# Masked keys of a stick-breaking attention: from TensorE products to a GpSimd multiplication

## The edit

The mask products and their operands are dropped; `scores` now signals after the logits. GpSimd multiplies, in `taken`, the 128 keys around the diagonal of each tile by a table of zeros and ones, between ScalarE's sigmoid and VectorE's scan; `kept` is left unmasked. GpSimd also makes the rounded copy `yB_hi` of the first seven pairs, and its split of the second half of the next layer's weights, `split_lo(D_OUTB, 1)`, now comes after that loop.

```diff
-            copy(bandbf[:, 0, :], ident)
-            copy(bandbf[:, 1, :], C("band")).then_inc(bf_ready, 1)
...
# GpSimd
+            def mask(r):
+                pool.wait_ge(taken_done, r + 1)
+                for i, at in round_tiles(r):
+                    keys = of_round(taken, r)[:, :, at + 128 * i:at + 128 * i + 128]
+                    last = pool.tensor_tensor(keys, keys, C("earlier").unsqueeze(1).broadcast_to([128, 2, 128]), ALU.mult)
+                last.then_inc(masked, 1)
             split_lo(D_OUTB, 0)
+            for r in range(ROUNDS + 2):
+                if r < ROUNDS:
+                    mask(r)
+                if r >= YB + 2 and (r - YB - 2) % 3 == 0:
+                    kt = (r - YB - 2) // 3
+                    pool.wait_ge(yb_done, kt + 1)
+                    pool.tensor_copy(yB_hi[:, kt, :], ybt[:, kt % 2, :]).then_inc(ybhi_done, 1)
             split_lo(D_OUTB, 1)
# ScalarE
-                if r >= YB + 1 and (r - YB - 1) % 3 == 0:
-                    yb_hi((r - YB - 1) // 3)
# VectorE, scans(r)
-                dve.wait_ge(taken_done, r + 1)
+                dve.wait_ge(masked, r + 1)
# TensorE, scores(r)
-                        mm(logits(r)[:, e, at:at + 128 * i + 128], qTb[side(e), kt, 128 * i:128 * i + 128],
+                        last = mm(logits(r)[:, e, at:at + 128 * i + 128], qTb[side(e), kt, 128 * i:128 * i + 128],
                            kTb[side(e), kt, 0:128 * i + 128], start=at == 0, stop=True, skip_group_check=True)
-                for i, at in round_tiles(r):
-                    for e in range(2):
-                        last = mm(logits(r)[:, e, at + 128 * i:at + 128 * i + 128], bandbf[:, 1, :], bandbf[:, 0, :],
-                                  start=False, stop=True, skip_group_check=True)
                 last.then_inc(scores_full, 1)
```

More of the change, by code:

```diff
@@ L31 @@
 _at = 0
-for _name, _n in (("ident", 128), ("band", 128), ("eps", 1), ("first32", 1), ("ones", 128), ("onesbd", 128), ("tri", 128), ("half0", 128), ("half1", 128),
+for _name, _n in (("ident", 128), ("earlier", 128), ("eps", 1), ("first32", 1), ("ones", 128), ("onesbd", 128), ("tri", 128), ("half0", 128), ("half1", 128),
                   ("decmask", 64), ("m1t", 64), ("id64", 64), ("lev", 32 * len(LEVELS)), ("negtri", 128), ("negones", 128), ("swap", 128),
@@ L66, in constants @@
     put("negones", -1.0)
-    put("band", np.where(p < c, 0.0, -BIG))
+    put("earlier", p > c)
     put("swap", (p + CH) % 128 == c)
@@ L129, in mixer_stack @@
         gt = sb("gt", [128, 16, 32])
-        bandbf = sb("bandbf", [128, 2, 128], BF16)
         nmx = sb("nmx", [128, 2, 4, HS])
@@ L426, in mixer_stack @@
         picks_ready, last_silu = sem("picks_ready"), sem("last_silu")
-        cz_done = sem("cz_done")
+        cz_done, masked = sem("cz_done"), sem("masked")
         v_moved = [sem(f"v_moved{s}") for s in range(2)]
@@ L1767, in gained @@
                     STT(dst(j), dst(j), gain(j), rbuf[:, (g + j) % 2, :], ALU.mult, ALU.mult).then_inc(kqn_done, 1)
-            dve.wait_ge(bf_ready, 3)
+            dve.wait_ge(bf_ready, 2)
             for b in range(2):
@@ L2674, in _ @@
             pe.wait_ge(kqn_done, 16)
-            pe.wait_ge(bf_ready, 1)
             def scores(r):
```

## The program it belongs to

```python
for blk in range(T // Q_BLOCK):                     # 4 tiles of 128 queries
    s0 = blk * Q_BLOCK; end = s0 + Q_BLOCK
    logits = einsum("bhtd,bhsd->bhts", q[:, :, s0:end], k[:, :, :end]) * Dh ** -0.5
    mask = s_idx[None, :] < t_idx[:, None]          # only keys before the query
    log_keep = where(mask, log_sigmoid(-logits), 0.0)
    after = sum(log_keep, -1, keepdims=True) - cumsum(log_keep, -1)
    wts = where(mask, exp(log_sigmoid(logits) + after), 0.0)
    outs.append(einsum("bhts,bhsd->bhtd", wts, v[:, :, :end]))
o = o * silu(z)
return o @ w_out
```

## The kernel as it stood

| | before |
|---|---|
| median of 3 runs | 1159.59 us (1159.42 to 1159.63) |
| the profiled execution's own time | 1159.38 us |
| its span in the profile | 1157.6 us |
| PE busy | 1114.9 us (96%) |
| DVE, ACT, POOL busy | 516.1, 514.7, 371.1 us |
| PE busy from 640 to 652 us | 11.93 of 12 us |
| DVE, ACT, POOL busy there | 10.52, 10.12, 0.00 us |
| PE's share of the chain that ended last | 83% |

### One profiled run, no edit

How to read it: one execution, slowest core, us unless ns; L and a number is a source line. 1 busy time by engine, 2 the same in 40 slices (tenths; PEclk the granted TensorE clock), 3 DMA queues, 4 the chain that set the end, 5 groups by cost and what they waited for, 6 DMA issues and landing times.

```text
span 1157.6 us, 20420 instructions
## 1 busy us (share of the span) xinstructions
PE 1114.9 (96%) x8466; PEld 879.9 (76%) x8466; DVE 516.1 (45%) x938; ACT 514.7 (44%) x907; POOL 371.1 (32%) x148
## 2 busy tenths in 40 slices
PE   5999999989999999999999999999999999999998
PEld 3688886767768889777776668888877777678767
DVE  4575553455543366242234882853013332331562
ACT  5223226753335534453365883433335434753530
POOL 0134342232246341434334001333343213433260
PEclk7999999999999999999999999999999999999999
DMA  9822331276751132234522101322232322224201
GB/s 315 261 69 83 109 100 46 73 256 210 231 185 38 38 109 64 83 98 139 128 73 73 38 1 37 109 86 79 91 102 59 107 80 72 75 79 156 97 1 73
DMA packets 103004, 119.32 MB, mean 103 GB/s; under 512 B 4679, under 2 KB 89207, under 8 KB 102791
## 3 DMA queue, kind: packets, MB, share of 16 engines
q1 hardware_dynamic: 99054, 115.08, 31.4%
q10 hardware_dynamic: 3864, 3.01, 0.9%
HBM read 110.75 MB, written 2.10 MB: 97 GB/s over the span
## 4 chain that ended last, share of the span: by engine, by line
PE 83%; ACT 6%; DVE 5%; issue 3%; DMA 1%; ACTq 1%; SPq 0%; POOL 0%; DVEq 0%
PE ps L2079 43%; PE ps L2876 4%; PE ps L2125 2%; PE ps L2472 2%; PE ps L2686 2%; PE ps L2721 2%; PE ps L2498 2%; PE ps L2163 1%; PE ps L2704 1%; PE ps L2220 1%; PE ps L2243 1%; PE ps L2296 1%; PE ps L2842 1%; PE ps L2829 1%; DMA ada_a<-in_w_ada_dram 1%
## 5 line engine op out<-in xcount | busy, mean ns | idle before, releaser
L615 POOL TENSOR_TENSOR wlo<-raw,whi 128x2048 fp32r<-128x2048 f32 x53 | 245.3, 4629 | 525.6 <-ACT whi L781 513.1
L781 ACT ACTIVATE whi<-raw 128x2048 fp32r<-128x2048 f32 x52 | 99.3, 1912 | 191.7 <-PE ps L2079 152.6
L621 POOL TENSOR_TENSOR wlo<-raw,whi 128x2048 fp32r<-128x2048 f32 x10 | 46.4, 4639 | 112.0 <-ACT whi L870 63.5
L1809 DVE TENSOR_TENSOR_SCAN taken<-kept,taken 128x255 f32<-128x255 f32 (+2 forms) x64 | 51.2, 852 | 21.4 <-ACT taken L1200 21.4
L1290 ACT ACTIVATE p<-sc,nmx 128x256 f32<-128x256 f32 x64 | 32.0, 501 | 45.9 <-PE ps L2829 44.7
L1906 DVE CUSTOM_DVE_ANT_0 sc<-ps,biast 128x256 f32<-128x256 f32 (+1 forms) x64 | 22.4, 393 | 65.7 <-PE ps L2818 36.8
L870 ACT ACTIVATE whi<-raw 128x2048 fp32r<-128x2048 f32 x11 | 21.1, 1917 | 63.2 <-PE ps L2079 63.2
L2079 PE MATMUL ps<-hC_hi,whi 128*128 128x512 f32 x184 | 47.0, 397 | 0.8 <-POOL wlo L615 0.8
L2079 PE MATMUL ps<-hC_lo,whi 128*128 128x512 f32 x184 | 45.5, 390 | 0.0
L2079 PE MATMUL ps<-hC_hi,wlo 128*128 128x512 f32 x184 | 45.4, 389 | 0.0
L2079 PEld LDWEIGHTS ps<-hC_hi,whi 128*128 128x128 f32 x184 | 33.7, 188 | 14.8 <-issue 6.4
(11 more groups left out here) (504 smaller groups left out, 2641.9 us busy)
## 6 DMA issues: line engine op xcount, KB each, us to landing
raw<-in_w_in_dram SPq DMA_DIRECT2D x24, 1024.0 KB, 5.1
raw<-in_w_in_a_dram SPq DMA_DIRECT2D x16, 1024.0 KB, 5.6
raw<-in_w_ada_dram SPq DMA_DIRECT2D x8, 1024.0 KB, 5.1
late_w<-in_w_ada_dram SPq DMA_DIRECT2D x8, 1024.0 KB, 5.7
raw<-in_w_kv_dram SPq DMA_DIRECT2D x8, 1024.0 KB, 5.2
raw<-in_w_in_b_dram SPq DMA_DIRECT2D x8, 1024.0 KB, 6.0
ada_a<-in_w_ada_dram SPq DMA_DIRECT2D x4, 1024.0 KB, 10.2
ada_b<-in_w_ada_dram SPq DMA_DIRECT2D x4, 1024.0 KB, 12.9
```

Of the source, the lines that this page charges most:

```text
L615: pool.tensor_tensor(wlo[:, s, :], raw[:, s, :], whi[:, s, :].bitcast(F32), ALU.subtract).then_inc(lo_ready, 1)
L621: pool.tensor_tensor(wlo[:, s, :], raw[:, s, :], whi[:, s, :].bitcast(F32), ALU.subtract).then_inc(lo_ready, 1)
L781: A(whi[:, s, :], raw[:, s, :], ACT.Copy).then_inc(hi_ready, 1)
L1809: last = dve.tensor_tensor_scan(taken[:, r % 3, keys], kept[:, r % 3, keys], taken[:, r % 3, keys], 0.0, ALU.mult, ALU.add)
```

## Forecast, written ahead of the run

TensorE was taken to bound the attention stage: 5.4 us off for mask products, 1.0 back for the wide round, 1.2 at the start, 0.5 at the end, net 2.7 us faster: 1156.9 us, range 1154.4 to 1161.0.

## Timing with the edit

The kernel needs nearly the same time, 0.24% more.

The kernel became slower: a median of 1162.5 us against 1159.59 us (19 runs of each), a ratio of 1.0024 with a 95% interval of 1.0015 to 1.0034. The forecast was 1156.9 us, range 1154.4 to 1161.0.

What follows compares the result with a forecast made beforehand.

Steps and rivals of the forecast that it cites:

- 0.62 us for a GpSimd product: Mask product of 128x256 on GpSimd, between sigmoid and scan: 619 ns, counted as 0.7 us with wake-up, 1.3 us for two.
- The 1.1 us of slack: Wide round: scans ended at 665.15, transposes began at 666.24; after the mask delay it would end about 0.15 us short.
- The round with two products: Round of four scans: 2.2 us of slack before its transposes, charged 1.3 us for two GpSimd products, so it has room.
- TensorE sets the pace: Attention stage, about 621 to 702 us: every piece of the steady chain of waits is a TensorE piece.
- 5.4 us for the products taken out: TensorE's mask products, 5.6% of the chain over 619 to 715 us: removal gains about 5.4 us, 0.77 us per pair.
- 1.2 us lost at the start: Stage start: the chain runs through a 2.70 us stretch of scans, so the bare mask delay costs about 1.2 us.
- 0.5 us lost at the end: Stage end: the last scans are awaited, so the mask delay costs about 0.5 us.
- The strongest way to slower: GpSimd products stretch to twice 0.62 us beside scans, pairs stay 8.62 us or longer, about 1163 us; slower given 0.16.
- 2.7 us on the added step: Losses from the GpSimd step: 1.0 us over seven pairs for the wide round, 1.2 at the start, 0.5 at the end.
- The late weight split had time: GpSimd's remaining weight split moves behind the masks; its products come only near 710 us, so it has time.

## Looking back

### Why the prediction was wrong

**Main cause: GpSimd's mask products and VectorE's two-input instructions, the scans above all, hold each other up, and the scans wait for the products.** The attention stage, from TensorE's first logits product to the last product of the first output unit, took 89.04 us before and 91.93 us after. With the products replaced by GpSimd fills that read nothing from SBUF, and the scans waiting for those, it took 85.2 to 86.0 us, and the kernel 0.9965 of the one before; the change took 1.0024. So reading products in place of fills cost 6.0 to 6.7 us, against a gain without that of 3.1 to 3.8 us (1.4 us of it from a weight split that the change moved, see below). The Trainium skill, page "SBUF — State Buffer", section "Who interferes with whom", says that a VectorE instruction with two SBUF inputs contends with a GpSimd instruction that reads SBUF and not with one that only writes it. The trace agrees: a scan of 383 columns beside a product took 1.41 us in place of 0.94, a VectorE product with one input in PSUM kept its 0.66 us, and scans of 511 columns beside fills took 1,210 ns against 1,206. It does not hang on the tile: products that read other tiles than the scans', run beside the old kernel's scans, stretched those of 383 columns to 1,111 ns on average.

**The step that failed: 0.62 us for a GpSimd product, 0.7 us with the wake-up, and scans of unchanged length.** The row for 619 ns came from another stage, between 238 and 300 us. Here a product took 1,060 ns on average, scans of 383 columns 1,242 ns in place of 941, and VectorE's subtraction 1.15 us in place of 0.67 in six of seven runs. The 1.1 us of slack ahead of the transposes of the 512-key tile had been charged 0.7 us for the mask; that round's product often took 0.87 us, and its scans then waited on VectorE behind everything that had been held up before. A pair of heads is three rounds, from the transposes of one 512-key tile to those of the next. In the three longest pairs TensorE waited 0.77 to 0.78 us for this round. The round with two products, which the forecast gave room, was waited for too, by 0.60 to 0.69 us in the same pairs:

```profile
644.79 0.88 PE L2709 MATMUL ps<-cs,taken 128*128 128x128 f32 x6 [0.60 <-DVE taken L1819]
```

VectorE's scans became a third of the chain of waits (33.0% from 653 to 672 us), and a pair grew from 8.62 us to 9.09 on average, where the forecast had it fall by 0.6.

**TensorE sets the pace: right for the old kernel.** With the masking left out altogether the kernel fell to 0.9954.

**5.4 us for the products taken out: too much.** Leaving the masking out, with the weight split moved as in the change, shortened the stage by 4.2 us. Of that, 1.4 us came from the first pair (10.24 to 8.83 us) and belongs to the moved split, as the next point tells. The products themselves were worth about 2.9 us: 2.4 us in the six steady pairs, 0.39 us each and not 0.77, because TensorE then waits for ScalarE's sigmoids once a pair, and the rest at both ends.

**1.2 us lost at the start: the sign was wrong.** The forecast read a 2.70 us stretch of scans in the old kernel's chain as work that a mask would delay. Two instructions of the old timeline show what it was:

```profile
631.21 4.67 POOL L615 TENSOR_TENSOR wlo<-raw,whi 128x2048 fp32r<-128x2048 f32 x1 [9.62 <-ACT whi L781]
632.63 3.79 DVE L1809 TENSOR_TENSOR_SCAN taken<-kept,taken 128x255 f32<-128x255 f32 x1 [1.07 <-ACT taken L1200]
```

One scan of 255 columns, which takes 0.66 to 0.69 us undisturbed, lasted 3.79 us, until 0.55 us after a GpSimd weight split had ended. The hold-up that decided this change stood in the trace before it. The change moved that split behind the masks. With the split moved and TensorE's products kept, the first pair took 8.87 us; in the change itself it took 9.12.

**0.5 us lost at the end: right for a bare step, too little for products.** From the last transposes of a 512-key tile to the end of the stage it took 18.05 us before, 18.35 and 18.66 us with the fills, and 19.55 us after the change.

**The strongest way to slower named this**, products stretched to twice their length beside the scans, with 1163 us against 1162.5 measured, and was given 0.16. That the number came so near is partly luck. It left out that VectorE is held up too; it had a pair at 8.62 us or somewhat more, where it was 9.09; and it counted a loss at the start, where there was a gain of 1.4 us.

**A bare step would have been cheap.** The forecast put 2.7 us on the added step; the fills show 0.4 to 1.2 us.

**Hold-up alone costs nothing in the steady part.** With products of this size running beside the old kernel's scans, and nobody waiting for them, the pair stayed at 8.62 us. What those kernels lost, they lost at the stage's start and end, where slack was missing, and some 1.4 to 1.9 us of it to a lower granted clock of TensorE behind the wait. Why the pairs after the change alternate between 8.4 and 9.9 us was not isolated; each long pair has one scan of 511 columns that took 1.68 us in place of 1.20.

**The late weight split had time, as forecast:** TensorE came to its products without a wait. It did hold VectorE's seventh subtraction, for 5.06 us, but no TensorE product waited for that. What it can do where it is not late enough showed when the rounded copies went back to ScalarE: the split then held one of the last scans for 4.9 us, and the kernel took 1.0084 of the one before.

### What to carry to other kernels

Before giving GpSimd a product over SBUF beside a busy VectorE, look in the trace for a pair of the two that overlap: an instruction longer than usual, here up to several times, that ends within about a microsecond of the other engine's end, always by the same amount for its size, is the sign. Then charge both engines' work of this kind as if one engine did it, and look at whether the held instruction is on the path. As an estimate: an instruction held up here took 0.28, 0.55, 0.81 and 1.08 us from the other's end for scans of 127, 255, 383 and 511 columns, 0.55 us for the subtraction, 0.52 us for a mask product and 0.41 us for a rounded copy. A pair of heads has two scans of each length, one subtraction, four products and one copy, 8.5 us in all; VectorE's product from PSUM, 0.66 us, makes it 9.1, beside the 9.09 us measured. At their undisturbed lengths the same pieces come to about 11.2 us, too much. The gain of taking work from the busiest engine goes only as far as the next wait in the loop: here 0.39 of 0.77 us in a pair.

### What the runs showed of the hardware

An instruction held up this way is not slowed in proportion. It begins at its usual place in the record and ends a fixed part later than the other one's end: held mask products 0.52 or 0.53 us after a scan of any length, a scan of 255 columns 0.54 or 0.55 us after a mask product of 0.7 to 1.0 us as well as after a weight split of 4.5 to 4.7 us.

In the profiled execution after the change, TensorE's granted clock fell near the end. Three stretches (TensorE's busy time first; the granted clock is the number ahead of the DMA share):

```profile
1120.00:1123.00 3.00, 3.00 (x12) 1.69 (x10) 2.46 (x4) 0.72 (x2) 0.00 (x0) 1.00 0.00 0
1123.00:1126.60 3.60, 3.60 (x18) 3.33 (x17) 2.78 (x3) 1.19 (x2) 1.31 (x2) 0.54 0.00 0
1126.60:1130.00 3.40, 3.40 (x14) 2.29 (x14) 2.35 (x3) 0.21 (x1) 1.23 (x1) 0.99 0.02 5
```

TensorE had been busy for all of the 3 us before. At 0.54 of full speed, close to the lower level of 1.2 GHz, the same sixteen products (L2926, L2921 before) took 3.62 us in place of 2.05. These 1.6 us are in the 4.0 us between the two profiled spans and are no part of the change's cost.

In three of the other kernels the granted clock fell to 0.50, the lower level, beside a long wait of TensorE in the stage. With the rounded copies back on ScalarE it fell at 704.4 us, while TensorE had been idle since 699.8; with products nobody waited for, at 697.2 us, while TensorE had been idle since 695.1; with these products and the split first, at 640.1 us, 1 us after a wait of 2.70 us. It stayed low for 6.8, 6.8 and 3.4 us, and TensorE's work in the stage took about 2.6, 1.9 and 1.4 us longer for it. So a wait cost more there than its own length. Whether the wait brought the fall about is not shown.
